# Moving the gate computation of a hybrid attention layer into the Q and V projections

## The edit

The 128 gate products are emitted ahead of the Q projection instead of behind the V tiles. The gate operations behind them are put into a list, and three of them are emitted after each of the 16 Q blocks and after each of the 16 V tiles; what is left is emitted behind the V tiles. The operations themselves, their order and their buffers are as before.

```diff
+                for tt in range(16):
+                    for kc in range(8):
+                        S.op("pe", lambda e, kc=kc, tt=tt: e.matmul(
+                            PS[6][:, tt * 16:(tt + 1) * 16],
+                            BIGA[:, kc * 2048 + tt * 128: kc * 2048 + (tt + 1) * 128],
+                            WTM[:, kc * 1040 + 1024: kc * 1040 + 1040],
+                            start=(kc == 0), stop=(kc == 7)),
+                            reads=[B_WTM, B_H[kc][tt // 4]], writes=[PB[6]])
+                GQ = []
+
+                def GQ_add(*a, **k):
+                    GQ.append((a, k))
+
+                def gq_pop(n):
+                    for _ in range(n):
+                        if GQ:
+                            a, k = GQ.pop(0)
+                            S.op(*a, **k)
+                GQ_add("dve", lambda e: e.tensor_copy(GT[:, 0:256], PS[6][:, 0:256]),
+                     writes=[PB[6], B_G])
...
+                GQ_add("act", lambda e: e.activation(SPc[:, 0:256], GX[:, 0:256], AF.Exp, scale=-1.0),
+                     writes=[B_G])
+                GQ_add("act", lambda e: e.activation(SPc[:, 0:256], SPc[:, 0:256], AF.Ln, bias=kcol[:, 2:3]),
+                     writes=[B_G])
+                GQ_add("pe", lambda e: e.matmul(PS[6][:, 0:256], tri_f, SPc[:, 0:256],
+                                              start=True, stop=True),
+                     reads=[B_G, B_cf], writes=[PB[6]])
+                GQ_add("pe", lambda e: e.matmul(PS[7][:, 0:256], ones_f, SPc[:, 0:256],
+                                              start=True, stop=True),
+                     reads=[B_G, B_cf], writes=[PB[7]])
...
                 for ci, ch in enumerate([2, 3, 0, 1]):
...
+                        gq_pop(3)
                 for tt in range(16):
...
-                    for kc in range(8):
-                        S.op("pe", lambda e, kc=kc, tt=tt: e.matmul(
-                            PS[6][:, tt * 16:(tt + 1) * 16],
...
-                S.op("dve", lambda e: e.tensor_copy(GT[:, 0:256], PS[6][:, 0:256]),
-                     writes=[PB[6], B_G])
...
+                    gq_pop(3)
+                gq_pop(10 ** 6)
                 PT = [sbt(ph, f"ptf{i}", 256, BF16) for i in range(4)]
```

More of the change, by code:

```diff
@@ new lines, in build_nc @@
+                GQ = []
[8 more added lines that the diff above has]
+                     writes=[PB[6], B_G])
+                GQ_add("dve", lambda e: e.tensor_tensor(
+                    AP(GX, 256, 0, [[16, 16], [1, 16]]), AP(GT, 256, 0, [[16, 16], [1, 16]]),
+                    AP(smalls, NSM, C_BG, [[0, 16], [1, 16]]), ALU.add),
+                    reads=[B_small], writes=[B_G])
@@ new lines, in build_nc @@
+                GQ_add("pe", lambda e: e.matmul(PS[7][:, 0:256], ones_f, SPc[:, 0:256],
+                                              start=True, stop=True),
+                     reads=[B_G, B_cf], writes=[PB[7]])
+                GQ_add("dve", lambda e: e.memset(OFFS[:, 0:16], 0.0), writes=[B_G])
+                for j in range(16):
+                    GQ_add("dve", lambda e, j=j: e.tensor_tensor(
+                        OFFS[:, (j + 1) * 16:(j + 2) * 16], PS[7][:, j * 16:(j + 1) * 16],
+                        OFFS[:, j * 16:(j + 1) * 16], ALU.add),
+                        writes=[B_G, PB[7]])
@@ new lines, in build_nc @@
+                GQ_add("dve", lambda e: e.tensor_tensor(CS[:, 0:256], PS[6][:, 0:256],
+                                                      OFFS[:, 0:256], ALU.add),
+                     writes=[B_G, PB[6]])
+                GQ_add("dve", lambda e: e.tensor_tensor(
+                    AP(MID, 128, 0, [[16, 8], [1, 16]]), AP(OFFS, 272, 0, [[32, 8], [1, 16]]),
+                    AP(OFFS, 272, 32, [[32, 8], [1, 16]]), ALU.add), writes=[B_G])
+                GQ_add("dve", lambda e: e.tensor_scalar(MID[:, 0:128], MID[:, 0:128], 0.5, None,
+                                                      ALU.mult), writes=[B_G])
@@ new lines, in build_nc @@
+                for j in range(16):
+                    GQ_add("dve", lambda e, j=j: e.tensor_tensor(
+                        AP(BIASF, 1024, j * 64, [[8, 8], [1, 8]]),
+                        AP(CS, 256, j * 16, [[0, 8], [1, 8]]),
+                        AP(MID, 128, 0, [[16, 8], [1, 8]]), ALU.subtract), writes=[B_G])
+                GQ_add("dve", lambda e: e.tensor_scalar(BIASF[:, 0:1024], BIASF[:, 0:1024], EXPSHIFT, 78.0,
+                                                      ALU.add, ALU.min), writes=[B_G])
@@ new lines, in build_nc @@
+                GQ_add("dve", lambda e: e.tensor_tensor(
+                    AP(AI, 64, 0, [[4, 16], [1, 4]]), AP(CS, 256, 12, [[16, 16], [1, 4]]),
+                    AP(GX, 256, 8, [[16, 16], [1, 4]]), ALU.add), writes=[B_G])
+                for j in range(16):
+                    GQ_add("dve", lambda e, j=j: e.tensor_tensor(
+                        AP(ARG, 512, j * 32, [[4, 8], [1, 4]]),
+                        AP(AI, 64, j * 4, [[0, 8], [1, 4]]),
+                        AP(MID, 128, 12, [[16, 8], [1, 4]]), ALU.subtract), writes=[B_G])
@@ new lines, in build_nc @@
+                GQ_add("dve", lambda e: e.tensor_scalar(ARG[:, 0:512], ARG[:, 0:512], 72.0, None,
+                                                      ALU.min), writes=[B_G])
+                GQ_add("act", lambda e: e.activation(SCL[:, 0:512], ARG[:, 0:512], AF.Exp,
+                                                   bias=kcol[:, 1:2]), reads=[B_kcol], writes=[B_G])
+                GQ_add("dve", lambda e: e.tensor_tensor(
+                    AP(LBA, 64, 0, [[8, 8], [4, 2], [1, 4]]),
+                    AP(CS, 256, 12, [[32, 8], [16, 2], [1, 4]]),
+                    AP(MID, 128, 12, [[16, 8], [0, 2], [1, 4]]), ALU.subtract), writes=[B_G])
@@ L436, in build_nc @@
+                GQ_add("act", lambda e: e.activation(LB[:, 0:64], LBA[:, 0:64], AF.Exp, bias=kcol[:, 3:4]),
+                     reads=[B_kcol], writes=[B_G])
+                GQ_add("act", lambda e: e.activation(GINV[:, 0:64], LBA[:, 0:64], AF.Exp, bias=kcol[:, 4:5],
+                                                   scale=-1.0), reads=[B_kcol], writes=[B_G])
                 for ci, ch in enumerate([2, 3, 0, 1]):
```

## What the kernel has to compute

```python
z = h @ w_in[l]
fq, fk, fv, ff, mq, mk, mv, mi, mf, mo = jnp.split(z, cuts, axis=-1)
fox_logf = jax.nn.log_sigmoid((ff + bg[:FOX_HEADS]).astype(jnp.float32))
...
F = jnp.cumsum(log_f.astype(jnp.float32), axis=-1)
...
s = jnp.einsum('bhqd,bhkd->bhqk', q[:, :, q0:q1], k[:, :, :q1]).astype(jnp.float32) * scale
s = s + F[:, :, q0:q1, None] - F[:, :, None, :q1]
...
p = jax.nn.softmax(s, axis=-1)
```

## The kernel as it stood

| | |
|---|---|
| median of 3 runs | 1601.67 us (1600.8 to 1674.01) |
| the profiled execution: its own time, its span | 1601.81 us, 1600.3 us |
| spans of the 8 cores | 1593.2 to 1600.3 us |
| busy share of the span: TensorE, ScalarE, VectorE | 79%, 44%, 40% |
| chain that ended last: TensorE, VectorE, ScalarE | 65%, 13%, 10% |

### Profiler output for the unedited kernel

The page is one execution under the profiler, slowest core; times in us unless marked ns, Lnnn a source line. Parts: engine busy times, 40 slices in busy tenths (PEclk is TensorE's granted clock), DMA queues, the critical chain, the costliest instruction groups (busy, mean ns, idle before and its releaser), DMA issues.

```text
span 1600.3 us, 22266 instructions; the slowest of 8 cores (1593.2 to 1600.3 us)
## 1 busy us (share of the span) xinstructions
PE 1268.4 (79%) x6868; PEld 608.4 (38%) x6868; DVE 633.0 (40%) x1190; ACT 711.2 (44%) x1478; POOL 71.3 (4%) x148
## 2 busy tenths in 40 slices
PE   0168949889849999666678527999999999999993
PEld 0023424444425544444433203444444444444441
DVE  0632155665634411566635552333333333310324
ACT  1265339999852342666756752222222222223221
POOL 2001000000000000100000001000000000000000
PEclk9778969989879999998989858999999999999996
DMA  9633002222131110300031434311111111060224
GB/s 202 102 105 53 1 7 41 41 41 41 21 42 19 20 27 0 54 1 1 1 105 53 140 123 71 53 26 26 27 27 26 27 27 27 14 124 20 106 105 158
DMA packets 40962, 84.34 MB, mean 53 GB/s; under 512 B 2448, under 2 KB 3728, under 8 KB 40720
## 3 DMA queue, kind: packets, MB, share of 16 engines
q0 software_dynamic: 19760, 40.54, 16.6%
q1 hardware_dynamic: 21088, 42.37, 7.8%
HBM read 106.66 MB, written 16.78 MB: 77 GB/s over the span
## 4 chain that ended last, share of the span: by engine, by line
PE 65%; DVE 13%; ACT 10%; issue 7%; DMA 5%; DVEq 0%; POOL 0%; ACTq 0%; POOLq 0%; SPq 0%
PE ps L1099 19%; PE ps L1187 8%; PE ps L577 7%; PE ps L1117 5%; PE ps L553 4%; PE ps L668 4%; DMA sb_wa<-wada 2%; PE ps L414 2%; DVE sb_rdf L585 2%; PE ps L457 2%; PE ps L443 2%; PE ps L732 2%; PE ps L721 2%; PE ps L686 2%; PE ps L971 1%
## 5 line engine op out<-in xcount | busy, mean ns | idle before, releaser
L1099 PE MATMUL ps<-sb_BIGA,sb_wu 128*128 128x512 bf16 x1408 | 312.6, 380 | 15.3 <-DMA sb_wu<-wup 15.3
L564 ACT ACTIVATE sb_ptf<-ps,sb_BIASF 128x256 bf16<-128x256 f32 x576 | 210.3, 530 | 20.9 <-PE ps L553 11.1
L1099 PEld LDWEIGHTS ps<-sb_BIGA,sb_wu 128*128 128x128 bf16 x1408 | 138.0, 98 | 183.4 <-issue 18.3
L577 PE MATMUL ps<-sb_ptf,sb_VA 128*128 128x256 bf16 x576 | 161.0, 284 | 46.2 <-ACT sb_ptf L564 21.0
L1106 ACT ACTIVATE sb_pref<-ps 128x512 bf16<-128x512 f32 x88 | 52.6, 598 | 281.8 <-PE ps L1099 281.8
L1109 DVE CAST sb_pref<-ps 128x512 bf16<-128x512 f32 x88 | 60.9, 692 | 281.1 <-PE ps L1099 281.1
L553 PE MATMUL ps<-sb_QZf,sb_QKf 128*128 128x256 bf16 x576 | 157.1, 285 | 0.0
L1117 PE MATMUL ps<-sb_pref,sb_dgf 128*128 128x512 bf16 x528 | 128.7, 378 | 17.9 <-ACT sb_SAFt L1123 9.8
L585 DVE RECIPROCAL sb_rdf<-ps 64x256 f32<-64x256 f32 x64 | 112.3, 1755 | 64.9 <-PE ps L553 47.6
L577 PEld LDWEIGHTS ps<-sb_ptf,sb_VA 128*128 128x128 bf16 x576 | 59.0, 102 | 135.2 <-issue 113.6
L1187 PE MATMUL ps<-sb_G,sb_BIGA 128*128 128x512 bf16 x440 | 98.2, 379 | 0.0
(11 more groups left out here) (151 smaller groups left out, 1606.7 us busy)
## 6 DMA issues: line engine op xcount, KB each, us to landing
sb_wa<-wada POOLq DMA_DIRECT2D x48, 256.0 KB, 4.2
sb_wu<-wup POOLq DMA_DIRECT2D x44, 256.0 KB, 3.5
sb_OT<-xT SPq DMA_DIRECT2D x4, 2048.0 KB, 13.1
sb_xbC<-xT SPq DMA_DIRECT2D x4, 2048.0 KB, 10.6
x1s<-sb_xbC SPq DMA_DIRECT2D x4, 2048.0 KB, 9.6
sb_xbE<-x1s SPq DMA_DIRECT2D x4, 2048.0 KB, 8.9
outT<-sb_xbE SPq DMA_DIRECT2D x4, 2048.0 KB, 7.6
sb_BIGA<-wdown POOLq DMA_DIRECT2D x5, 704.0 KB, 20.8
```

Source lines behind the costliest of these rows:

```text
L564: S.op("act", lambda e: e.activation(PT[pt][:, 0:nq], PS[sbk][:, 0:nq], AF.Exp, bias=BIASF[:, bcol:bcol + 1]), reads=[B_G], writes=[PB[sbk ...
L577: S.op("pe", lambda e: e.matmul(PS[ob][:, oc0:oc0 + nq], VA[:, (j * 8 + h) * 128:(j * 8 + h + 1) * 128], PT[pt][:, 0:nq], start=(j == 0), ...
L1099: S.op("pe", lambda e, sl=sl, kc=kc, blk=blk, b=b: e.matmul(PS[b][:, :], W[sl][:, kc * 128:(kc + 1) * 128], BIGA[:, kc * 2048 + blk * 512: ...
```

## Expected

TensorE was taken to bound the Q and V projections, and a serial VectorE and ScalarE chain the gap behind them. 24.4 - 2.3 - 2.5 = 19.6 us won gave 1582 us, range 1575 to 1589.

## Measured

Change in run time: -1.2%.

The changed kernel took 1582.08 us (median of 8 runs, 1581.35 to 1663.04) against 1601.24 us before (8 runs, 1600.45 to 1765.78). The ratio is 0.9882, 95% interval 0.9870 to 0.9894: 1.2% faster, about 19 us. In the profiled executions the slowest core's span fell from 1600.3 to 1581.3 us.

The account below looks back on a forecast made before the run.

Parts of the forecast that it names:

- The gap gives back 24.4 us: Between the last V eviction's start and the first attention exponential: the 25.26 us gap shrinks to about 0.8, giving back 24.4 us.
- The 0.8 us allowed for the first score product and its mask: Time expected to remain between the start of the last V eviction and the first exponential: about 0.8 us.
- TensorE stalls 2.5 us before the fp32 products: In the Q projection, TensorE waits while ScalarE evicts the second Q block and takes the logarithm: estimated 2.5 us.
- The fp32 products cost 2.1 to 2.4 us: The cumulative sum's two fp32 products, now between the second and third Q block, take 2.1 to 2.4 us of TensorE's path.
- A clock drop after the stall loses about as much as the attention wins: Attention starting at full clock may win 1 to 2 us; a clock drop after the new stall would lose about as much.
- The 128 gate products only move: The gate products, now ahead of Q, keep their 5.6 us, overlapping weight loads before and after alike.
- The way to a slower kernel: Gate products and stall halve the clock through Q's 28 us, costing 28 against 19.6: 1610 us; slower by over 2%: 0.01.

## Review

### Why the prediction was right

The main cause, outright: a serial chain of 65 small gate operations stood between the last V tile and the first attention exponential, with TensorE idle, and the change put it under the Q and V projections, where VectorE and ScalarE had time. With the gate products moved and the chain left behind V, the kernel took 1598.87 us against 1598.92 before (ratio 0.9997); with 48 of the 65 operations under the V tiles it won 13.9 us; with all of them under Q and V, 19 us.

The predicted time was 1582 us, from a sum of 24.4 us won in the gap, less 2.3 us for the fp32 products and 2.5 us of stall; 1582.08 was measured. Step by step, with the numbers of the slowest core where no other is named:

- **The gap gives back 24.4 us.** Right, a little low: on the slowest core the time from the last V eviction to the first exponential fell from 25.26 to 0.28 us, 25.0 us. The 0.8 us allowed for the first score product and its mask were too many: their operands are ready, and TensorE runs them while ScalarE still evicts V.
- **TensorE stalls 2.5 us before the fp32 products.** Right: 2.58 us. TensorE takes its products in order, so the Q products behind the fp32 product wait with it, though nothing holds them. The Trainium skill, "TensorE: Matmul & The Clock Gate", Part 2 on the steps of a matmul, says the same: matmuls stay in program order, and only weight loads are pulled ahead. The trace agrees: no product starts in those 2.58 us.
- **The fp32 products cost 2.1 to 2.4 us.** Too much: 0.93 us, and 1.5 us in the mean of 8 cores. The duration came from the gap of the kernel before, where TensorE had been idle for 3.16 us and its granted clock was 0.50; the first of the two took 1.19 us there, and 0.67 us under the Q projection at full clock. The two also overlap: even in that gap they held TensorE for 1.84 us (207.17 to 209.01). On three cores of the changed kernel they cost 0.94 us, and on the five whose clock had just fallen 1.84 us; there the excess is part of the clock drop below.
- **A clock drop after the stall loses about as much as the attention wins, so both count for nothing in the sum.** The loss is shown, the win is not. The clock fell to 0.50 for some 3 us, on five cores as the stall ended and on two 1.3 to 1.4 us behind it; the eighth core had lost it before. Putting the fp32 products two Q blocks later took the stall and the drop away, and the stretch from the K projection to the first exponential went from 64.6 to 60.3 us (means of 8 cores): 4.3 us, of which some 2.6 us are the stall, so some 1.7 us the drop. The attention took 1.2 us less from its first exponential to its last (229.7 to 228.5 us, means of 8 cores that lie between 228.6 and 230.9 us in the kernel before), but with TensorE kept busy through the old gap, so that the clock stayed at 1.00, the kernel won nothing (ratio 0.9999). So this term was a loss of some 1.7 us, and it offsets the step above.
- **The 128 gate products only move.** Right to 0.2 us: moved alone they left the stretch from the K projection to the first exponential at 83.9 us in the mean, and 0.2 us longer among cores whose fp32 products ran at the same clock. Back to back they take 3.38 us for 128, 25 ns each ((3.38 - 0.17) / 127). The Trainium skill, "TensorE: Matmul & The Clock Gate", section on the back-to-back issue gap, gives about 25 ns as the least from start to start for so few columns; the trace agrees.
- **The way to a slower kernel: gate products and stall bring the clock to half for the 28 us of Q.** The clock did fall, but it was back within some 3 us of dense products, so the price was 1.7 us and not 28.

On the slowest core the terms add up: 25.0 won, less 2.58, 0.93 and 1.7, is 19.8 us; its first exponential came 19.67 us earlier (229.19 to 209.52), 0.2 us of it because the K projection ended earlier in this execution (last product at 144.91 against 145.13). Its span fell by 19.0 us, so some 0.7 us were lost behind that point; no run shows where. The mechanism was right, but that the time was met to 0.1 us is luck: the gap gave 0.6 us more and the fp32 products cost 1.4 us less than the sum has them, and a clock drop of 1.7 us that the sum set to nothing took most of that away. A change that also moves the fp32 products behind the fourth Q block won 22.1 us.

### What to carry to other kernels

A chain of small dependent operations between two stages costs its full length when the next stage waits for its last result; look for a window in which the busiest engine does almost nothing, and ask how early the chain's inputs exist. When the chain is dealt out under dense work, place its products on the in-order engine late enough that their operands are ready: here two blocks of delay were worth 4.3 us between the K projection and the first exponential. Take a duration from rows at the clock at which the operation will run: the same fp32 product took 1.19 us in the idle gap and 0.67 us under dense work.

Ask also which part of a chain the next stage needs. The first exponential reads only the table `BIASF`, and in the kernel before that is complete at 221.41 us (220.72 + 0.69), 7.8 us before the exponential starts:

```profile
220.72 0.69 DVE L513 TENSOR_SCALAR sb_BIASF<-sb_BIASF 128x1024 f32<-128x1024 f32 x1
```

The 22 operations behind it make `SCL`, `LB` and `GINV` for later stages. The exponential waits for them because they share the token `B_G` and because three of them stand ahead of it on ScalarE. Moving only these 22 behind the first attention tiles could give back up to 7.8 us; no run tested it.

### What the runs showed of the hardware

TensorE's granted clock also fell without any idle time. In five of the 32 cores profiled in the four kernels that make the gate products ahead of Q (the change, the gate products moved alone, the chain under V alone, the late fp32 products), it went to 0.50 at the end of the 128 products of 16 columns, while TensorE was busy without a break. Core 1 of the kernel with the late fp32 products, windows over the gate products, behind them and after:

```profile
145.00:148.00 3.00, 3.00 (x122) 3.00 (x121) 3.00 (x1) 0.60 (x1) 2.29 (x5) 1.00 0.68 102
148.00:151.00 3.00, 3.00 (x21) 1.21 (x18) 0.45 (x1) 1.91 (x1) 0.34 (x1) 0.50 0.87 101
152.00:156.00 4.00, 4.00 (x20) 1.78 (x19) 0.61 (x2) 3.64 (x7) 0.00 (x0) 1.00 1.03 151
```

PE is busy for 3.00 of 3.00 us in the first two windows, and the clock still halves in the second; this core reached its first exponential 1.6 us later than the other seven (61.7 against 60.1 us from its last K product). In the changed kernel seven of eight cores lost the clock at the stall of 2.6 to 2.7 us (five as it ended, two 1.3 to 1.4 us later), and the eighth had lost it at the end of the gate products; at the stall of 1.7 us in the kernel with the chain under V alone, none of eight did.
